# A decoder layer on one core: buffers, order and state update ahead of the output projection are rearranged

### What is the reference?

```python
mod = silu(c) @ ada_w + ada_b                       # six groups: shift, scale, gate, twice
h = rms_norm(x, norm1_w) * (1 + sc1) + sh1
u_pool, q_a, k_a, v_a, q_d, k_d, v_d, z, b_raw, a_raw = split(h @ w_in)
y_pool = pool_mixer(u_pool, ...)
y_att  = moba_attention(q_a, concat(past_k, k_a), concat(past_v, v_a), pos0)
o_c, S_new = gated_delta_rule(q_c, k_c, v_c, g, beta, S0)     # for one token: S*exp(g) + k (beta (v - S^T k))
y_dn = rms_norm(o_c, dn_norm_w) * silu(z)
x = x + g1 * (concat(y_pool, y_att, y_dn) @ w_out)
h2 = rms_norm(x, norm2_w) * (1 + sc2) + sh2
x = x + g2 * ((silu(h2 @ w_gate) * (h2 @ w_up)) @ w_down)
```

### What does the change do?

- The first two blocks of output weights (`wout` 0 and 1) are loaded to places outside the ring, and one more place (in `hT`) is used; the order of the loads follows.
- A modulation group is split into its products (A) and its turn and sum (B), and these stand at other places of the order, all of them before the last keys or just behind them.
- The decoding state: the product of the old state with the keys on TensorE (`step_old`) goes; GpSimd scales the old state, multiplies it by the keys and subtracts it from the diagonal form of the values, and the spread over the partitions then also sums it. The state stages stand before the page values, and the product with the queries goes to two banks by halves of the partitions, with idle matmuls between.
- The folds of the page values are done four at a time, from four buffers.

```diff
-             "GBC KR ROWS KK W6 K6 TI VR L1 K7 KROW W0 K8 M1 VROW L2 K9 M2 TAILS L3 S K10 M3 A4 H0 K11 L4 M4 H1 A5 H2 "
-             "L5 K12 M5 A6 H3 K13 H4 L6 K14 M6 POOL H5 UA K15 A7 H6 OQ OWN UB DMAX UC H7 UD A8 DEXP HE V0 A9 XA V1 XB "
-             "V2 XC V3 XD V4 MX V5 V6 MW0 V7 VE MD MW1").split()
+             "GBC KR ROWS KK W6 K6 TI VR L1 K7 KROW W0 K8 M1 VROW L2 K9 M2 TAILS A4 L3 S K10 M3 B4 H0 A5 K11 L4 M4 B5 "
+             "H1 A6 H2 L5 K12 M5 B6 A7 H3 K13 OQ B7 H4 A8 L6 K14 M6 B8 H5 A9 UA K15 B9 H6 POOL OWN XB UB DMAX UC XC "
+             "H7 UD DEXP HE V0 XD V1 MX V2 V3 V4 F0 MW0 V5 V6 MW1 V7 VE MD").split()
...
-    AHEAD = [("v", (n // HALVES, n % HALVES)) for n in range(4)]
+    AHEAD = {("v", (0, 0)): 4, ("v", (0, 1)): 0, ("v", (1, 0)): 1, ("v", (1, 1)): 3, ("wout", 0): 2, ("wout", 1): 4}
...
+        stg4 = [stg[:, 0, :], stg[:, 1, :], smpT[:, 1, :, :].rearrange("p a c -> p (a c)")[:, 0:AW], s_all[:, :]]
...
-            def step_old():
-                pe.wait_ge(sem("S_in"), 16 * 4)
-                pe.wait_ge(sem("qk_d"), 1)
-                state_product("kS", 2, Ss, GC)
...
             def step_new():
                 pe.wait_ge(sem("Snew"), 1)
-                state_product("qS", 2, Ss, 0)
+                halves = [opened(f"qS{h2}", 6 + h2) for h2 in range(2)]
+                for c in range(GC):
+                    for q in range(NS):
+                        for h2 in range(2):
+                            r = 64 * h2
+                            last = mm(halves[h2][r:r + 64, c * NS + q:c * NS + q + 1], Ss[r:r + 64, q, c, :],
+                                      cv[r:r + 64, c, T + q:T + q + 1])
...
+                        if q % 4 == 3 and (c, q) != (GC - 1, NS - 1):
+                            for _ in range(3):
+                                mm(halves[0][:, 3 * P:4 * P], ident[:, :], ident[:, :])
...
-            def fold(q):
-
-                pe.wait_ge(sem("pv_masked"), q + 1)
-                if q == 0:
+            def fold(half):
+
+                pe.wait_ge(sem("pv_masked"), 4 * half + 4)
+                if half == 0:
                     opened("y8", 6)
-                g = 32 * (q % 4)
-                last = mm(bank[6][g:g + 32, :], selc[:, q, :], stg[:, q % 2, :], q < 4, q >= 4)
-                if q < NS - 1:
+                for q in range(4 * half, 4 * half + 4):
+                    g = 32 * (q % 4)
+                    last = mm(bank[6][g:g + 32, :], selc[:, q, :], stg4[q % 4], half == 0, half == 1)
+                if half == 0:
                     last.then_inc(sem("folded"), 1)
...
+            g.wait_ge(sem("S_in"), 16 * 4)
+            g.wait_ge(sem("kbT"), 1)
+            step(g.tensor_tensor(sv[:, 0, :, :], cv[:, GC:2 * GC, T:NT], bgs[:, 0, :, :], ALU.mult))
+            step(g.tensor_tensor(sv[:, 1, :, :], cv[:, 2 * GC:3 * GC, T:NT], bgs[:, 0, :, :], ALU.mult))
+            full(g, "Pt61")
+            vd = P1[:, :, :, :].rearrange("p n h i -> p (n h i)").rearrange("p (q c w) -> p q c w", q=NS, c=GC)
+            for c in range(GC):
+                step(g.tensor_tensor(Ss[:, :, c, :], Ss[:, :, c, :], bgs[:, 1, c, :].unsqueeze(2).to_broadcast([P, NS, DV]),
+                                     ALU.mult))
+                step(g.tensor_tensor(Sx[:, :, c, :], Ss[:, :, c, :], sv[:, 0, c, :].unsqueeze(2).to_broadcast([P, NS, DV]),
+                                     ALU.mult))
+                step(g.tensor_tensor(vd[:, :, c, :], i64[:, :].unsqueeze(1).to_broadcast([P, NS, DV]),
+                                     sv[:, 1, c, :].unsqueeze(2).to_broadcast([P, NS, DV]), ALU.mult))
+                step(g.tensor_tensor(vd[:, :, c, :], vd[:, :, c, :], Sx[:, :, c, :], ALU.subtract))
+            g.sem_inc(sem("vdiag"), 1)
...
+            ahead(("v", (0, 0)), turns[turns.index(("win", win_order[-1])) + RING])
+            ahead(("v", (0, 1)), turns[turns.index(("k", (NS - 1, 0))) + RING])
+            ahead(("v", (1, 0)), turns[turns.index(("k", (NS - 1, 1))) + RING])
+            ahead(("v", (1, 1)), turns[turns.index(("k", (NS - 1, 1))) + RING])
+            ahead(("wout", 0), ("v", (5, 0)))
+            ahead(("wout", 1), ("v", (6, 0)))
```

More of the change, by code:

```diff
@@ L116, in build @@
     split = [it for it in stream[stream.index(("wout", 0)):] if it[0] != "ada"]
-    AHEAD = [("v", (n // HALVES, n % HALVES)) for n in range(4)]
+    AHEAD = {("v", (0, 0)): 4, ("v", (0, 1)): 0, ("v", (1, 0)): 1, ("v", (1, 1)): 3, ("wout", 0): 2, ("wout", 1): 4}
     turns = [it for it in stream if it not in AHEAD]
     place = {it: (n % RING, n // RING) for n, it in enumerate(turns)}
-    place.update({it: (RING + n, 0) for n, it in enumerate(AHEAD)})
+    place.update({it: (RING + n, 0) for it, n in AHEAD.items()})
     ctx = ExitStack()
@@ L215, in build @@
         place_of += [flat[:, TT * GH * P:TT * GH * P + SLOT], flat[:, 3 * TT * GH * P:3 * TT * GH * P + SLOT],
-                     proj[:, QC0:KC0 + AC, :].rearrange("p c t -> p (c t)")[:, 0:SLOT], vql[:, 0:SLOT]]
+                     proj[:, QC0:KC0 + AC, :].rearrange("p c t -> p (c t)")[:, 0:SLOT], vql[:, 0:SLOT],
+                     hT[:, :, :].rearrange("p c t -> p (c t)")[:, 0:SLOT]]
         osq = smpT[:, 0, :, :].rearrange("p a c -> p (a c)")[:, 0:GC * NT].rearrange("p (c t) -> p c t", c=GC)
@@ L690, in dn_carry @@
             def dn_carry():
+                keep_awake(6, 5)
                 pe.wait_ge(sem("S1"), 1)
@@ L737, in step_new @@
                 pe.wait_ge(sem("Snew"), 1)
-                state_product("qS", 2, Ss, 0)
+                halves = [opened(f"qS{h2}", 6 + h2) for h2 in range(2)]
[5 more added lines that the diff above has]
+                                      cv[r:r + 64, c, T + q:T + q + 1])
+                            if c == GC - 1 and q == NS - 1:
+                                closed(last, f"qS{h2}")
+                        if q % 4 == 3 and (c, q) != (GC - 1, NS - 1):
+                            for _ in range(3):
+                                mm(halves[0][:, 3 * P:4 * P], ident[:, :], ident[:, :])
             def out_sums():
@@ L748, in own_scores @@
                 pe.wait_ge(sem("own_diag"), 1)
+                keep_awake(6, 6)
                 pe.wait_ge(sem("k_scored"), NS)
@@ L756, in own_scores @@
                 for half in range(2):
-                    b = opened(f"sT{half}", 4 + 3 * half, 2)
+                    b = opened(f"sT{half}", 3 + half, 2)
                     for n in range(NPG // 2):
@@ L763, in page_weights @@
             def page_weights():
-                keep_awake(5, 5)
+                keep_awake(5, 8)
                 pe.wait_ge(sem("diags"), 1)
@@ L797, in page_values @@
                 read_by(f"pv{q}", ("v", (q, HALVES - 1)))
-                if q:
-                    fold(q - 1)
             def page_end():
                 keep_awake(4, 8)
-                closed(fold(NS - 1), "y8")
+                closed(fold(1), "y8")
                 keep_awake(5, 4)
@@ L809, in page_end @@
                 closed(last, "yT8")
-            def ada_pair(j):
-                ada(j)
-                ada_turn(j)
             go = {
-                "W": project, "BA": lambda _: decay_inputs(), "CEXT": lambda _: cached_rows(), "A": ada_pair,
+                "W": project, "BA": lambda _: decay_inputs(), "CEXT": lambda _: cached_rows(), "A": ada, "B": ada_turn,
                 "QSUM": lambda _: head_sums("qss", "q_sq", lambda c: mixT[:, c, :], 2),
@@ L832, in _ @@
                 "UA": lambda _: dn_values(), "UB": lambda _: state("state1", 0, 5, "vn", 1),
-                "UC": lambda _: dn_carry(), "UD": lambda _: dn_out(), "XA": lambda _: step_old(),
-                "XB": lambda _: step_spread(), "XC": lambda _: step_new(), "XD": lambda _: out_sums(),
+                "UC": lambda _: dn_carry(), "UD": lambda _: dn_out(), "XB": lambda _: step_spread(), "XC": lambda _: step_new(), "XD": lambda _: out_sums(),
                 "OWN": lambda _: own_scores(), "DEXP": lambda _: page_weights(),
-                "V": page_values, "VE": lambda _: page_end(),
+                "V": page_values, "VE": lambda _: page_end(), "F": fold,
             }
@@ L1317, in dn_out @@
                 freed(v.tensor_copy(pdT[:, :, 0:T], b[:, :].rearrange("p (c t) -> p c t", c=GC)), "oT")
[L1319 to L1332, removed]
+                v.wait_ge(bank_free[5], frees_at("oT"))
+                v.wait_ge(bank_free[7], frees_at("qS1"))
+                v.sem_inc(sem("o_done"), 1)
             def step_spread(_):
@@ L1346, in step_new @@
             def step_new(_):
[L1347 to L1350, removed]
+                for h2 in range(2):
+                    r = slice(64 * h2, 64 * h2 + 64)
+                    b = full(v, f"qS{h2}")
+                    freed(v.tensor_copy(pdT[r, :, T:NT], b[r, 0:GC * NS].rearrange("p (c q) -> p c q", c=GC)), f"qS{h2}")
             def out_norm(_):
@@ L1384, in own_scores @@
                           f"sT{half}")
```

(28 more changed lines are left out.)

### What did one profiled run look like?

The page is one execution under the profiler, slowest core; times in us unless marked ns, Lnnn a source line. Parts: engine busy times, 40 slices in busy tenths (PEclk is TensorE's granted clock), DMA queues, the critical chain, the costliest instruction groups (busy, mean ns, idle before and its releaser), DMA issues.

```text
span 581.1 us, 10239 instructions
## 1 busy us (share of the span) xinstructions
PE 533.4 (92%) x3941; PEld 445.5 (77%) x3941; DVE 341.5 (59%) x536; ACT 165.7 (29%) x240; POOL 55.5 (10%) x128
## 2 busy tenths in 40 slices
PE   6979999897897988987999789999999999999997
PEld 4557776674787767766664149889999999999996
DVE  3622479477898778974233536487645664545441
ACT  3301112611132122212000215255434343433420
POOL 6800000000106700010001000000000000000000
PEclk8879998997999899997887889999999999999999
DMA  9995586276088458658555999596756564555201
GB/s 291 320 319 197 142 265 210 73 201 214 20 253 273 137 195 264 218 171 305 177 169 173 362 356 296 163 290 202 234 166 197 156 207 155 172 174 174 78 14 37
DMA packets 98918, 116.53 MB, mean 201 GB/s; under 512 B 6301, under 2 KB 81262, under 8 KB 98854
## 3 DMA queue, kind: packets, MB, share of 16 engines
q1 hardware_dynamic: 94946, 107.56, 58.0%
q0 software_dynamic: 1744, 4.04, 2.5%
q10 hardware_dynamic: 2180, 4.28, 2.1%
HBM read 113.04 MB, written 2.99 MB: 200 GB/s over the span
## 4 chain that ended last, share of the span: by engine, by line
PE 67%; DVE 20%; DMA 4%; ACT 3%; issue 3%; ACTq 1%; SPq 1%; DVEq 0%
PE bank L345 64%; DVE mats L952 5%; DVE s_all L1072 4%; DVE prod L952 4%; DMA ring<-in_ada_w_dram 2%; DMA ring<-in_w_out_dram 2%; DVE cv L1175 1%; PE bank L396 1%; PE bank L382 1%; PE bank L553 0%; DVE cv L1177 0%; SPq L265 0%; ACT adaS L1573 0%; PE bank L919 0%; DVE smpT L952 0%
## 5 line engine op out<-in xcount | busy, mean ns | idle before, releaser
L345 PE MATMUL bank<-a_hi,w_part 128*128 128x264 f32 x832 | 152.1, 284 | 0.7 <-DVE a_lo L1504 0.7
L952 DVE TENSOR_TENSOR w_part<-ring,w_part 128x2048 fp32r<-128x2048 f32 (+1 forms) x38 | 84.8, 2236 | 84.0 <-ACT w_part L1755 84.0
L345 PEld LDWEIGHTS bank<-a_hi,w_part 128*128 128x128 f32 x832 | 128.8, 188 | 1.0 <-issue 0.9
L345 PE MATMUL bank<-a_lo,w_part 128*128 128x264 f32 x416 | 117.9, 283 | 0.0
L1755 ACT ACTIVATE w_part<-ring 128x2048 fp32r<-128x2048 f32 (+1 forms) x38 | 70.9, 1870 | 85.7 <-PE bank L345 74.8
L345 PE MATMUL bank<-hT,ring 128*128 128x264 f32 x352 | 83.2, 395 | 1.8 <-ACT proj L1595 1.8
L345 PEld LDWEIGHTS bank<-hT,ring 128*128 128x128 f32 x352 | 67.0, 193 | 15.6 <-issue 4.2
L345 PEld LDWEIGHTS bank<-a_lo,w_part 128*128 128x128 f32 x416 | 78.4, 189 | 0.1
L345 PE MATMUL bank<-hid_hi,w_part 128*128 128x264 f32 x352 | 64.9, 285 | 0.0
L345 PEld LDWEIGHTS bank<-hid_hi,w_part 128*128 128x128 f32 x352 | 54.5, 188 | 0.1
L345 PE MATMUL bank<-hid_lo,w_part 128*128 128x264 f32 x176 | 49.7, 282 | 0.0
(11 more groups left out here) (341 smaller groups left out, 565.8 us busy)
## 6 DMA issues: line engine op xcount, KB each, us to landing
ring<-in_ada_w_dram SPq DMA_DIRECT2D x24, 1024.0 KB, 8.2
ring<-in_cache_k_dram SPq DMA_DIRECT2D x64, 256.0 KB, 3.4
ring<-in_w_in_dram SPq DMA_DIRECT2D x11, 1024.0 KB, 5.8
ring<-in_w_gate_dram SPq DMA_DIRECT2D x11, 1024.0 KB, 5.3
ring<-in_w_up_dram SPq DMA_DIRECT2D x11, 1024.0 KB, 5.4
ring<-in_cache_v_dram SPq DMA_DIRECT2D x36, 256.0 KB, 3.4
ring<-in_w_down_dram SPq DMA_DIRECT2D x8, 1024.0 KB, 5.1
ring<-in_w_out_dram SPq DMA_DIRECT2D x4, 1024.0 KB, 10.1
```

What stands on the lines that cost most here:

```text
L345: return pe.matmul(out, lhsT, rhs, start=start, stop=stop, skip_group_check=True)
L952: return v.tensor_tensor(out, a, b_, op)
```

### What were the times without the change?

| | |
|---|---|
| median of 3 runs | 584.33 us (582.53 to 584.79) |
| profiled execution, its own time | 582.81 us |
| its span in the profile | 581.1 us |
| TensorE busy | 533.4 us (92%) |
| VectorE busy | 341.5 us (59%) |
| ScalarE busy | 165.7 us (29%) |
| GpSimd busy | 55.5 us (10%) |
| mean granted clock of TensorE | 0.943 |
| moved over the span | 116.53 MB, 201 GB/s |

### What was predicted before the run?

Transfers were taken to set the end of the page products: late slots, then a full queue. 13 us saved there, less 2 us for the state moved ahead, gave about 11 us gained: 573 us, between 566 and 580.

### Faster or slower?

Slower: a run takes 0.7% more time than it did.

The changed kernel took 588.18 us (median of 20 runs, 581.63 to 591.11); the kernel before took 583.54 us in 20 runs beside it. The ratio is 1.007, with a 95% interval of 1.0044 to 1.0096: it is slower by some 4 us. The forecast was 573 us, between 566 and 580. Single executions of either kernel spread over 8 to 9.5 us, and the two profiled ones differ by 6.9 us (spans 581.1 and 588.0); so rows tell where time went, and ratios tell how much. All ratios here leave out the slow executions, those more than 1.5% above the fastest of their kernel: 3 of the 20 of the changed kernel, and in the experiments 4 of the 11 with three modulation groups moved and 2 of the 4 with both moves.

The account below looks back on a forecast made before the run.

Parts of the forecast that it names:

- the page stage: From first to last page product: slots freed earlier, nine blocks of values and weights in 27 us; some 34 us, before 46.7.
- The tail: The fold and turn behind the last page product, before the output projection: would keep about 8.7 us.
- the cost of moving the state ahead: State update and query product ahead of the page weights: 4.04 us TensorE, 1.61 VectorE plus an addition, about half regained; 2 lost.
- The rival named in the prediction: GpSimd's eight state operations take 43 us, first page product some 21 us late, about 594 us; slower by over 0.5%: 0.06.

### Why was the prediction wrong?

The forecast was a gain of 11 us, 13 from a shorter page stage less 2 for moving the state update ahead of it, to 573 us; the kernel took 588.18 us against 583.54 before.

**The main cause.** The change made the page stage 10 us shorter, much as forecast, and lost more than that ahead of it. The largest loss that the runs show is that the spread of the decoding state and its product with the queries stand ahead of the page weights, on a chain in which TensorE and VectorE take turns, rather than among the page products, where TensorE waits for transfers. With these two stages moved back among the page products alone the kernel took 577.67 us, 0.9915 of the time before instead of 1.007: about 9 us less, and faster than before the change. A second loss is the place of the modulation groups ahead of the last key products: with three of them one stage later alone it took 0.9996, 2.6 to 4 us less. With both moves it took 575.65 us (median of four executions), a gain of 1.4 to 2% over the kernel before.

**Right: the page stage.** The prediction held that from the third page product on, 6 us after the first starts, nine blocks of 1.05 MB would come at the full rate in 27 us, and that the last product would end 34 us after the first starts instead of 46.7. It ended 36.8 us after. The transfers stood still until 5.7 us behind the start and then ran at 350 GB/s for 27 us, which is nine such blocks; so the mechanism held. At the end the last four halves of values were multiplied in one stretch of 6.12 us, at a granted clock of 0.50 up to 348 us. The tail was expected to keep 8.7 us and took 6.9.

**Wrong: the cost of moving the state ahead, counted as 2 us.** This is the step that failed. The prediction took 4.04 us for the product, 1.61 us and an addition for VectorE, and set half of it off against a modulation group that leaves; half of 5.65 is already 2.8. Measured, the stretch from the last key product to the first page product grew by 7.0 us even with that group gone, and fell by 13.6 us when the two stages were moved back. Three things were missing. The nine idle matmuls in the product were not counted: three of them took 1.65 us, and without them alone the kernel took 0.9992 of the time before, about 4.5 us less than with them. The clock was not counted: from 290 to 300 us it was granted at 0.50, the 1.2 GHz level, and the product with its idle matmuls took 8.6 us, where the same instructions took 4.9 us at 1.00 among the page products. And VectorE's part, 1.40 us for the products and 1.22 us for the sum at 283 to 286 us, stood between the softmax of the pages and the carried state, so all of it came on top: the carried state's product starts 2.6 us later behind the last key product than with the stages moved back.

**Wrong: a step that was left out.** The prediction treated the last key product as fixed. It came 11.6 us later in the profile, 9.2 of them in the stretch in which the groups were moved. Splitting a modulation group into its products and its turn does save what it aims at: TensorE waited six times, 0.81 us each and 4.9 us in all, ahead of the turn of a group before, and 0.2 us after. But a group's products and its turn use one bank. In one place the next group's products follow the turn directly; TensorE waits 3.82 us until VectorE, which has the delta level ahead of it, empties the bank, and VectorE then waits 3.31 us for the attention scores behind those products. With that group behind the attention head the two key products around it are again 11.74 us apart, as before the change, instead of 15.14. So 3.4 us of the 9.2 are shown. Two other waits of VectorE in that stretch, 4.6 us for the delta values and 2.4 us for a level, were still 3.0 and 2.2 us when their groups moved; what makes up the rest was not isolated.

**The rival named in the prediction did not come.** It had the first page product late by 21 us through GpSimd, at 2.63 us for each of eight operations. They took 1.04 to 1.40 us and were done 16 us ahead of the matmuls that need them. The row that it was priced from was an exception: its neighbour of the same line, on 252 columns instead of 248, took 0.61 us (GpSimd's timeline of the kernel before):

```profile
190.45 0.61 POOL L1959 TENSOR_TENSOR x_nat<-x_nat 128x252 f32<-128x252 f32 x1
```

The kernel became slower in another way, one that the prediction had in its sum and priced too low.

### What carries over to other kernels?

Before moving work out of a stage, ask what bounds that stage: in the one here that waited for transfers the two stages were nearly free (2 us), and on a chain in which the engines take turns they cost their whole length and more (13.6 us), a good part of it at the lower clock. Price moved work with its idle matmuls, and at the clock of its new place. Where work is split to save a wait on one engine, look at the buffer that both halves share and at what stands behind it in the other engine's order: 4.9 us of TensorE's waits went, and one new wait of 3.8 us kept VectorE, which the key products go by, waiting for 3.3 us.

### What did the hardware show?

The same work ran at either level of the clock. In the changed kernel TensorE was busy without a break from 290 to 300 us and was granted 0.50; a few microseconds before, between 284 and 288 us, it had waited 1.77 and 0.64 us. In the run with the two state stages moved back among the page products the same stretch of the span, with other work in it, had 1.00. What made the clock fall was not isolated.

```profile
280.00:290.00 10.00, 7.59 (x61) 5.91 (x61) 6.17 (x21) 2.10 (x9) 0.00 (x0) 0.83 0.75 211
290.00:300.00 10.00, 10.00 (x79) 9.02 (x77) 1.06 (x5) 0.00 (x0) 0.00 (x0) 0.50 0.22 80
```
```profile
280.00:300.00 20.00, 19.22 (x151) 13.02 (x151) 6.92 (x21) 2.38 (x10) 1.15 (x2) 1.00 0.34 112
```

So the idle matmuls between the quarters of the product ran at the low clock themselves: three of them took 1.65 us, and 0.94 us at 1.00. (Start:end, length, then busy time of TensorE, its weight loads, VectorE, ScalarE and GpSimd, the granted clock, the DMA share and GB/s; the first fence is the changed kernel, the second the run with the state stages moved back.)

Short VectorE operations also took longer where GpSimd's new work ran beside them. VectorE's timeline of the changed kernel, in which GpSimd's products run from 255.47 us on:

```profile
247.20 0.20 DVE L946 TENSOR_TENSOR modT<-modT,constT 128x36 f32<-128x36 f32 x1
...
247.64 0.29 DVE L1088 TENSOR_SCALAR smpT<-smpT,st 128x128 f32<-128x128 f32 x1
...
256.61 1.07 DVE L946 TENSOR_TENSOR modT<-modT,constT 128x36 f32<-128x36 f32 x1
...
257.92 0.91 DVE L1088 TENSOR_SCALAR smpT<-smpT,st 128x128 f32<-128x128 f32 x1
```

An addition of 36 elements took 1.07 us instead of 0.20, and ended at 257.68, just behind GpSimd's operation of 256.58 to 257.62; a scaling took 0.91 us instead of 0.29, and ended at 258.83, just behind the next one (257.70 to 258.74). The Trainium skill, in "SBUF — State Buffer", section "SBUF: two separate sides", says that the two engines share a pair of ports, and that an operation of VectorE with two inputs in SBUF (where that of GpSimd reads SBUF), or in a two-port mode, and one of GpSimd exclude each other there: whichever starts first holds the pair for its whole length, while the other is blocked. The trace agrees for the addition, which has two inputs in SBUF; whether the scaling runs in a two-port mode no row shows. The delays last to about the end of a GpSimd operation, and come to 1.5 us together. TensorE then waits 1.46 us for the end of that scaling (its row at 259.15 us), in a place where it had no wait before the change; all four runs above have the same delays, so what they cost the kernel is open.
